# A first conditioning group cut in a half and two quarters, with four projection tiles fed slice by slice

## What was changed

The first group is computed as one half (256 columns per strip, slices 0 to 3) and two quarters (128 columns, slices 4 and 5, 6 and 7), each a part with its own row, turn and sum. Tokens and context are loaded before the vectors, and squared two slices at a time, first all of the tokens. The splits of blocks 0 to 3 stand between slices of the norm. Tiles 0 to 3 are formed together, slice by slice, with the parts' products and turns in between. Units of the later groups move from slots 1 to 16 to slots 3 to 16: two at slot 3, two at slot 16.

```diff
-        PIECES = [(0, 0, 4), (0, 4, 6), (0, 6, 8), (1, 0, 4), (1, 4, 6), (1, 6, 8)]
+        PART_KTS = [range(0, 4), range(4, 6), range(6, 8)]
...
             sp.dma_start(CST[:], A["cst"]).then_inc(cst_in, 16)
+            sp.dma_start(CV[:, 0:4 * KT], A["cvec"]).then_inc(cst_in, 16)
+            sp.dma_start(X[:, :, 0:256], A["x"].rearrange("p (k t) -> p k t", k=KT)).then_inc(x_in, 16)
+            sp.dma_start(X[:, :, 256:512], A["ctx"].rearrange("p (k t) -> p k t", k=KT)).then_inc(ctx_in, 16)
             sp.dma_start(VEC[:], A["vec"]).then_inc(vec_in, 16)
             sp.dma_start(MOD[:].rearrange("p a b -> p (a b)"), A["bmod"]).then_inc(vec_in, 16)
...
+                        for c in range(6):
+                            p, k0 = c // 2, 4 * (c % 2)
+                            to = MW[:, k0:k0 + 4] if p == 0 else MQ[:, p - 1, k0:k0 + 4]
...
-                            for s in ([], [], [0], [1], [], [2, 3])[c]:
+                            for s in {1: [0, 1], 3: [2, 3]}.get(c, []):
                                 load(0, s, A["wproj"][s * P:s * P + P, :], 8)
...
             def proj(l):
                 for i in range(NSLOT[l]):
-                    if l == 0 and 1 <= i < 15:
-                        unit(1 + (i + 1) // 8, (i + 1) % 8)
+                    if l == 0 and 2 <= i < 16:
+                        unit(1 + i // 8, i % 8)
...
                 for kt in range(KT):
-                    if key == (0, "n1") and kt % 4 == 0:
+                    if key == (0, "n1") and kt in (0, 4, 6):
                         if kt:
-                            lo(3)
-                            lo_split(0, 1, 8)
-                        mod_half(kt // 4)
+                            lo(kt - 1)
+                        if kt == 4:
+                            lo_split(0, 2, 8)
+                        mod_part((0, 4, 6).index(kt))
+                    if key == (0, "n1") and kt in (1, 2, 5):
+                        lo_split(0, {1: 0, 2: 1, 5: 3}[kt], 8)
...
             roots(0, 4)
-            lo_split(0, 0, 8)
...
+            def part_units(p):
+                w = P if p else 256
+                if p:
+                    pe.wait_ge(part_ev, p)
+                for kt in range(KT):
+                    if kt % 4 == 0:
+                        pe.wait_ge(mw_ready[2 * p + kt // 4], 16)
                     for j in range(4):
+                        ins = mm(GB[32 * j:32 * j + 32, 0:w], CV[:, 4 * kt:4 * kt + 32],
+                                 MQ[:, p - 1, kt, j, :] if p else MW[:, kt, j, :], start=kt == 0, stop=kt == 7)
+                ins.then_inc(part_mm, 1)
...
-                half_units(0)
-                acc_sum(0, 512)
-                half_units(1)
-                half_units(2).then_inc(half_mm, 1)
+                pe.wait_ge(acc_done, 7)
+                for q in range(4):
+                    ins = mm(STAT[:, q:q + 1], Y[:, 2 + q // 2, P * (q % 2):P * (q % 2) + P], cst("ones"), start=True,
+                             stop=True)
+                ins.then_inc(stat_mm, 1)
+                part_units(0)
                 norm_spread(0, 4)
-                turn_half(0)
-                half_units(3)
-                part(0, [0, 1], (nl_ready, 0))
-                half_units(4)
-                half_units(5).then_inc(gb_done, 1)
-                turn_half(1)
-                part(0, [2, 3], (nl_ready, 0))
-                part(1, [0, 1, 2, 3])
-                for k in range(4, 8):
-                    for b in (0, 1):
-                        ins = part(b, [k], (nl_ready, 0))
-                        if k == 7:
-                            ins.then_inc(blk_used, 1)
+                turn_part(0)
+                wides(0, (0, 1))
+                part_units(1)
+                wides(1, (0, 1))
+                turn_part(1)
+                wides(0, (2, 3))
+                wides(1, (2, 3))
+                toks(2, range(3))
+                part_units(2)
+                toks(2, (3,))
+                toks(3, (0,))
+                turn_part(2)
+                toks(3, (1, 2, 3))
+                for ks in ((4, 5), (6, 7)):
+                    for k in ks:
+                        wide(0, k)
+                        wide(1, k)
+                    toks(2, ks)
+                    toks(3, ks)
...
-                    if 2 <= i < TPROJ[l] - IS_L[l] or l == 2 and i == 1:
+                    if (2 if l else 4) <= i < TPROJ[l] - IS_L[l] or l == 2 and i == 1:
...
-                    if l == 0 and 1 <= i < 17:
-                        mod_unit(1 + (i - 1) // 8, (i - 1) % 8)
+                    if l == 0:
+                        for u in (0, 1) if i == 3 else (14, 15) if i == 16 else [i - 2] if i > 3 else ():
+                            mod_unit(1 + u // 8, u % 8)
```

More of the change, by code:

```diff
@@ L211, in build @@
         MIDH, MIDL = {t: MID[t][:, 0] for t in MID}, {t: MID[t][:, 1] for t in MID}
-        MW = sb("MW", [P, 2, KT, 4, 256], at=w0)
+        MW = sb("MW", [P, KT, 4, 256], at=w0)
+        MQ = sb("MQ", [P, 2, KT, 4, P], at=w0 + 32768)
         GW = {"A": GWA, "B": sb("GWB", [P, 4, 512], at=w0 + 69632)}
@@ L270, in build @@
         vec_in, cst_in, x_in, ctx2_in, lam_in = sem("vec_in"), sem("cst_in"), sem("x_in"), sem("ctx2_in"), sem("lam_in")
+        ctx_in = sem("ctx_in")
         tab_in = [sem(f"tab_in{l}") for l in range(NLAYER)]
@@ L274, in build @@
         mw_ready = [sem(f"mw_ready{c}") for c in range(6)]
-        half_mm, half_ev, half_turn, half_add = sem("half_mm"), sem("half_ev"), sem("half_turn"), sem("half_add")
+        part_mm, part_ev, part_turn, part_add = sem("part_mm"), sem("part_ev"), sem("part_turn"), sem("part_add")
         gw_ready = {k: sem(f"gw_ready_{k}") for k in GW}
@@ L450, in tile_bank @@
                 return banks[3 if i == TPROJ[l] - 2 else 2]
-            return banks[i % 3]
+            return banks[3 if (l, i) == (0, 3) else i % 3]
         LATE_SPLITS = [{2 + 2 * b: BASE[l] + NPROJ[l] - n + b for b in range(n)} for l, n in enumerate((3, 3, 2))]
@@ L533, in _ @@
             sp.dma_start(CST[:], A["cst"]).then_inc(cst_in, 16)
+            sp.dma_start(CV[:, 0:4 * KT], A["cvec"]).then_inc(cst_in, 16)
+            sp.dma_start(X[:, :, 0:256], A["x"].rearrange("p (k t) -> p k t", k=KT)).then_inc(x_in, 16)
+            sp.dma_start(X[:, :, 256:512], A["ctx"].rearrange("p (k t) -> p k t", k=KT)).then_inc(ctx_in, 16)
             sp.dma_start(VEC[:], A["vec"]).then_inc(vec_in, 16)
             sp.dma_start(MOD[:].rearrange("p a b -> p (a b)"), A["bmod"]).then_inc(vec_in, 16)
-            sp.dma_start(CV[:, 0:4 * KT], A["cvec"]).then_inc(cst_in, 16)
-            sp.dma_start(X[:, :, 0:256], A["x"].rearrange("p (k t) -> p k t", k=KT)).then_inc(x_in, 16)
-            sp.dma_start(X[:, :, 256:512], A["ctx"].rearrange("p (k t) -> p k t", k=KT)).then_inc(x_in, 16)
             def load(n4, s, src, kts):
@@ L562, in _ @@
                     if l == 0:
[L564 to L568, removed]
-                            for s in ([], [], [0], [1], [], [2, 3])[c]:
+                        for c in range(6):
+                            p, k0 = c // 2, 4 * (c % 2)
+                            to = MW[:, k0:k0 + 4] if p == 0 else MQ[:, p - 1, k0:k0 + 4]
+                            rows = c if p == 0 else 1 + p
+                            at, n = (0, 4096) if p == 0 else (512 * k0, 2048)
+                            sp.dma_start(to.rearrange("p a b c -> p (a b c)"),
+                                         A["wmod0"][P * rows:P * rows + P, at:at + n]).then_inc(mw_ready[c], 16)
+                            for s in {1: [0, 1], 3: [2, 3]}.get(c, []):
                                 load(0, s, A["wproj"][s * P:s * P + P, :], 8)
@@ L737, in row_out, with row_part, first_squares @@
                 act_f(ROW[:], GB[:], ACT.Copy).then_inc(gb_ev, 1)
[L739 to L754, removed]
+            def row_part(p):
+                cols = slice(P * PART_KTS[p][0] // 2, P * (PART_KTS[p][-1] + 1) // 2)
+                act.wait_ge(part_mm, p + 1)
+                act_f(ROW[:, cols], GB[:, 0:cols.stop - cols.start], ACT.Copy).then_inc(gb_ev if p == 2 else part_ev, 1)
+            def first_squares(n):
+                half, c = n // 4, n % 4
+                j = 3 * half + c - 1
+                if c == 0:
+                    act.wait_ge(ctx_in if half else x_in, 16)
+                elif j >= 2:
+                    act.wait_ge(acc_done, j - 1)
+                out = Y[:, 2 + half, :] if c == 0 else Y[:, j % 2, :]
+                act_f(out.rearrange("p (a b) -> p a b", a=2), X[:, 2 * c:2 * c + 2, 256 * half:256 * half + 256],
+                      ACT.Square).then_inc(acc_sq, 1)
             def late_squares(key, c):
@@ L793, in norm_hi @@
                 for kt in range(KT):
+                    if key == (0, "n1") and kt == 2:
+                        hi_split(0, 1, 8)
                     if key == (0, "n1") and kt == 4:
-                        hi_split(0, 1, 8)
-                        row_half(1)
```

(149 more changed lines are left out.)

## The program it belongs to

```python
def modulation(cond, w_ada, b_ada):
    m = jax.nn.silu(cond) @ w_ada + b_ada
    return [t[..., None, :] for t in jnp.split(m, 6, axis=-1)]

h = modulate(rms_norm(x, norm1_g[i]), sh1, sc1)      # h * (1 + scale) + shift
hc = modulate(rms_norm(ctx, norm1_g[i]), csh1, csc1)
a_z, bq, bk, bv, cq, ck, cv = split_proj(h @ w_in[i])
```

## Baseline

| | |
|---|---|
| median of 3 runs | 1589.35 us (1587.81 to 1592.61) |
| profiled execution | 1590.45 us, span 1588.4 us |
| TensorE matmul busy | 1517.3 us (96%) |
| VectorE / ScalarE busy | 1105.1 us (70%) / 837.8 us (53%) |
| TensorE busy, 0 to 40 us | 17.8 us |
| TensorE busy, 40 to 140 us | 100.0 us |
| granted TensorE clock, 20 to 30 / 30 to 40 / 40 to 50 us | 0.90 / 0.76 / 1.00 |
| bytes moved from 10 to 40 us | 395 to 424 GB/s |

### Its profile

The page is one execution under the profiler, slowest core; times in us unless marked ns, Lnnn a source line. Parts: engine busy times, 40 slices in busy tenths (PEclk is TensorE's granted clock), DMA queues, the critical chain, the costliest instruction groups (busy, mean ns, idle before and its releaser), DMA issues. The chain is left out here.

```text
span 1588.4 us, 27175 instructions
## 1 busy us (share of the span) xinstructions
PE 1517.3 (96%) x9444; PEld 1268.4 (80%) x9444; DVE 1105.1 (70%) x1986; ACT 837.8 (53%) x1526; POOL 94.8 (6%) x160
## 2 busy tenths in 40 slices
PE   4999989999999999899899999999999998799997
PEld 2777667688888888887789998998788886488886
DVE  4464874798786477786678876774678855788865
ACT  3442882544444322465656665546566644566653
POOL 0111000110000011020000000000000000000000
PEclk9999999999999999999999999999999999899999
DMA  9775105665632488452067555542756587445563
GB/s 377 273 234 196 41 2 212 218 225 184 206 119 83 167 262 284 128 156 82 30 260 270 185 148 156 180 126 102 289 160 186 177 302 272 175 131 186 178 186 113
DMA packets 79685, 288.27 MB, mean 181 GB/s; under 512 B 9280, under 2 KB 12864, under 8 KB 71664
## 3 DMA queue, kind: packets, MB, share of 16 engines
q1 hardware_dynamic: 61056, 190.23, 37.8%
q0 software_dynamic: 18544, 96.90, 17.0%
HBM read 283.16 MB, written 1.05 MB: 179 GB/s over the span
## 5 line engine op out<-in xcount | busy, mean ns | idle before, releaser
L1213 DVE TENSOR_TENSOR WLO<-RAW,WHI 128x1024 fp32r<-128x1024 f32 (+1 forms) x376 | 412.2, 1101 | 154.3 <-ACT WHI L726 153.9
L726 ACT ACTIVATE WHI<-RAW 128x1024 fp32r<-128x1024 f32 (+1 forms) x376 | 357.0, 957 | 141.8 <-PE B L1973 86.5
L1971 PE MATMUL B<-HHL,WHI 128*128 128x256 f32 (+1 forms) x1184 | 397.8, 336 | 8.7 <-DVE HHL L1886 3.4
L1972 PE MATMUL B<-HHL,WHI 128*128 128x256 f32 (+1 forms) x1184 | 392.0, 331 | 0.0
L1973 PE MATMUL B<-HHL,WLO 128*128 128x256 f32 (+1 forms) x1184 | 391.9, 331 | 0.0
L1971 PEld LDWEIGHTS B<-HHL,WHI 128*128 128x128 f32 x1184 | 225.5, 190 | 42.2 <-issue 16.7
L1988 PE MATMUL B<-HHL,WHI 128*128 128x512 f32 x704 | 244.2, 400 | 1.7 <-DVE HHL L1322 1.7
L1973 PEld LDWEIGHTS B<-HHL,WLO 128*128 128x128 f32 x1184 | 225.6, 191 | 21.2
L1972 PEld LDWEIGHTS B<-HHL,WHI 128*128 128x128 f32 x1184 | 225.8, 191 | 19.6
L1986 PE MATMUL B<-HHL,WLO 128*128 128x256 f32 x704 | 184.4, 282 | 0.0
L1988 PE MATMUL B<-MID,WHI 128*128 128x512 f32 x462 | 163.5, 400 | 4.3 <-DVE WLO L1213 4.2
(11 more groups left out here) (266 smaller groups left out, 2183.4 us busy)
## 6 DMA issues: line engine op xcount, KB each, us to landing
RAW<-in_wup SPq DMA_DIRECT2D x176, 512.0 KB, 3.7
GWR<-in_wmod POOLq DMA_DIRECT2D x27, 1024.0 KB, 8.0
RAW<-in_wdn SPq DMA_DIRECT2D x64, 384.0 KB, 3.2
RAW<-in_wproj SPq DMA_DIRECT2D x44, 512.0 KB, 4.6
RAW<-in_wdn SPq DMA_DIRECT2D x64, 320.0 KB, 3.2
WDU<-in_wdot POOLq DMA_DIRECT2D x32, 512.0 KB, 5.0
WDD<-in_wdot POOLq DMA_DIRECT2D x32, 512.0 KB, 4.8
GWA<-in_wmod POOLq DMA_DIRECT2D x15, 1024.0 KB, 5.9
```

What stands on the lines that cost most here:

```text
L726: act_f(WH[s][:, 0:kts, :], RAW[s][:, 0:kts, :], ACT.Copy).then_inc(hi_done, 1)
L1213: v.tensor_tensor(WL[s][:, 0:kts, :], RAW[s][:, 0:kts, :], WH[s][:, 0:kts, :].bitcast(F32), ALU.subtract).then_inc(lo_done, 1)
L1971: mm(bank[:, 0:t], wh, a, start=first and k == ks[0], stop=False)
L1972: mm(bank[:, 0:t], wh, b, start=False, stop=False)
```

## Timing with the edit

Slower: a run takes 0.61% more time than it did.

The changed kernel took 1598.91 us (median of 6 runs, 1596.64 to 1601.84) against 1588.58 us for the kernel before (6 runs, 1584.40 to 1594.36): a ratio of 1.0061, 95% interval 1.0046 to 1.0077, about 9.7 us slower. Its profiled execution took 1598.09 us, with a span of 1596.0 us.

The account below looks back on a forecast made before the run. TensorE was taken to set the end, busy without a gap from about 40 to 150 us, so its waits count. Opening 2 + unit 2 0.5 + unit 15 3.1 = 5.6 us on 1589.35: 1595 us, range 1589 to 1600.

Parts of the forecast that it names:

- the opening: Start of the kernel up to the first projection products: later TensorE restart and later second slice, costing about 2 us.
- The wait for unit 15's buffer: At slot 16, unit 13 frees the buffer 2.6 us before it is needed, reload takes 5.7 us: TensorE waits about 3.1 us.
- The wait for unit 2: At slot 3, the third unit needs the first buffer again after one tile: about 0.5 us of waiting.
- The restart: First projection product at 30.1 us, block 0's split standing between the norms: TensorE restarts 1 us later than at 29.04 us.
- The gap: Second slice, behind another split, norm and low part (2.9 us), comes some 1.6 us after the slow first three products.
- The way to the other side: Opening and reload: freed row and turn start products near 28.5 us, quicker clock, reload in time; 1584 us; faster 0.10.
- the wait for the second part's turn: In the opening, TensorE's 0.5 us wait for the second turn goes; four tiles side by side give it work.

## Afterwards

### Why the prediction was right in its direction and too small

The forecast was 1595 us, 5.6 us slower, in a range of 1589 to 1600 us. The kernel took 1598.91 us; its ratio of 1.0061 (1.0046 to 1.0077) is about 9.7 us. By the traces the loss is 9.2 us up to the attention, 3.6 us more than forecast: 1.8 us more in the opening, 0.5 us more at the first of two waits for a buffer, and 1.5 us of slow work that the sum did not have, with 0.2 us less at the second wait. The main cause of the whole loss is the spacing of the later conditioning groups' units. A unit is one slice of such a group, and its weights come by turns into one of two buffers. With two units at the first of their slots (a slot is the place of one projection tile) and two at the last, TensorE waited 1.04 us for unit 2 and 2.92 us for unit 15, and lost 1.5 us more to the lower clock behind the second wait. With the old spacing put back alone the kernel took 1594.0 us instead of 1598.91 us (the means differ by 4.9 us, with two standard errors of 1.7 us), and those waits were gone from its trace. The second cause is the splits of the weight blocks between the slices of the first norm: with the splits of blocks 0 and 1 moved ahead of the norm as well, the kernel took 1590.89 us, 3.0 us less by the means, with two standard errors of 1.6 us, and a ratio of 1.0010 (1.0000 to 1.0021) to the kernel before.

- **The wait for unit 15's buffer (forecast 3.1 us, measured 2.92 us): right.** It followed from the order of the units, the 5.7 us that a load took to land before, and the 2.6 us of work between units 13 and 15. The load issued at 154.77 us landed 5.1 us later, just ahead of the unit's first product at 159.97 us. The Trainium skill, "DMA: Bandwidth & Descriptors", section "Anatomy of one DMA — SWDGE (gpsimd) path", gives 2.0 us and 436 GB/s for such a load; an estimate from it is 4.4 us for 1 MB, and the trace does not agree, with no load of these two buffers landing in under 5.0 us.
- **What stood behind that wait: missed.** The forecast took the wait as time and nothing behind it, a term put at nothing without a reason. The granted clock from 160 to 165 us was 0.71 instead of 1.00, a mean between 2.4 and 1.2 GHz, and four products of the attention (tile QKB) took 1.91 us against 1.03 us. The 1.5 us are half as much again as the wait.
- **The wait for unit 2 (forecast 0.5 us, measured 1.04 us): right in kind, mis-sized.** One tile stands between unit 0 and unit 2, and the load of 1 MB, issued at 64.75 us among those of the weight blocks, let unit 2 begin only 7.2 us later, at 71.99 us.
- **The opening (forecast 2 us, measured 3.8 us): the mechanism right, the term mis-sized.** The forecast added a restart of TensorE 1 us later and a gap of 1.6 us ahead of the second slice, and took off a wait of 0.5 us. The trace shows 2.0 us, 2.31 us and 0.50 us, which is the whole 3.8 us. *The restart:* the split of block 0 did stand between the norms, as forecast, and the first product came at 31.01 us against a forecast 30.1 us and a restart at 29.04 us before. The conditioning group's half was put to end at 24.9 us and ended at 25.75 us, because the products of its second four slices ran at half the rate (3.59 us, against 1.93 us before). How large this part came out was chance: with the old spacing put back, the same program up to there ran these products in 1.93 us in its profile, ended the half at 23.98 us and restarted at 29.24 us, so that the forecast lies between the two. *The gap:* ScalarE made the high half of block 1 only after the second slice's high part, so VectorE waited 1.13 us before it could begin the split. The clock did not add to this sum: it was 0.58 from 35 to 40 us, where it had been 1.00 before, but from the restart to the third unit's place the work took 31.9 us in both kernels. In part that is chance as well: with the units apart again, and the first quarter's products wholly at 1.2 GHz, it took 32.9 us.
- **The way to the other side** (row and turn freed from the splits, products from 28.5 us on, the reload in time; 1584 us) did not come about. The first norm began at 27.29 us, against 26.87 us before, although ScalarE's row no longer stood behind a split: the half that it waits for ended at 25.75 us, against 24.3 us before. The reload came 2.92 us late.
- **What the change did gain** was the wait for the second part's turn: 0.5 us of idle time before, none in the trace after. Feeding four tiles side by side gave TensorE work there, as the forecast said, but that wait was worth only this much.

What stays open is the last 1.6 us (0.0 to 3.3 us) of the kernel with the old spacing and the early splits. Its trace is 1.6 us behind the kernel before at the third unit: TensorE restarts 1.3 us later (30.37 us against 29.04 us), its work behind that takes 0.8 us longer, and the wait of 0.5 us is gone. A kernel that also has the half's loads and the sums of squares in the old order was not run.

### What to carry to other kernels

Moving work to a later place in an engine's order moves the moments at which its buffers come free; with two buffers, no two uses of the same one may stand closer than a reload takes, here 5 us or more. An engine that feeds the bottleneck should do the work that depends on nothing (here the weight splits) while it waits, not between the steps of the chain that the bottleneck waits for. And idle time of TensorE is priced with the work behind it: a wait of 2.9 us ahead of the attention cost 4.4 us here.

### What the hardware showed that was not expected

The same products behind nearly the same idle stretch at the same place ran at either rate: 3.59 us behind an idle 1.25 us in the changed kernel, 1.93 us behind an idle 1.28 us in the kernel with the old spacing, which is the same program up to that point, and 3.64 us behind an idle 1.26 us in the kernel with the old spacing and the splits ahead of the norm. In all three, the work before the idle stretch ran at the lower rate (3.64 us). So one profile is not enough to price such a stretch. Where TensorE had work without a break there (the kernel with the old spacing, and the sums of squares between the half's two sets of products), the one trace of it shows the quick rate, 1.93 us. The records of the granted clock begin at 25.6 us in the first of these traces, at 21.4 us in the second, at 26.4 us in the third and at 21.2 us in the last, each at 1.00: ahead of the quick products, and behind the slow ones or at their very end.

The quarter's products have half the columns of the half's: 64 of them took 1.95 us at the quicker clock, as long as 32 of the half's (1.93 us), so cutting the group finer cost TensorE no time in these products.
